# Block 1's opening: modulation chunks loaded in turn with x's tiles, and hT's row blocks scaled pair by pair

## The chip, the cores and the metric

The kernel runs on one core of one Trainium2 chip, in float32, with a batch of one. The metric is the device time of one execution in microseconds (us); lower is better.

## The reference, cut to what matters

Three different blocks are applied to x (1024 positions of 1024 features) one after the other. The change touches only the opening of the first:

```python
mod   = silu(c)     @ w_ada + b_ada     # c: 1024 numbers, w_ada: 1024 x 3072
mod_c = silu(c_ctx) @ w_ada + b_ada
shift, scale, gate = split(mod, 3)      # 1024 columns each; shift_c, scale_c likewise
hl = rmsnorm(x,   g) * (1 + scale)   + shift      # x:   1024 x 1024
hc = rmsnorm(ctx, g) * (1 + scale_c) + shift_c    # ctx:  256 x 1024
q, k, v, g_att = parts of hl @ w_in ;  kc, vc = parts of hc @ w_in
```

After it come a neighbourhood attention with short and long convolutions beside it, an output projection, and the second and third blocks.

## The kernel before, in words

Each engine (TensorE, VectorE, ScalarE, GpSimd and the SyncE queue that issues the loads) has its own instruction stream and runs it in order. The Python functions are named for the engine: `pe_modulate` and `pe_norm` write TensorE's stream, `dve_...` VectorE's, `act_...` ScalarE's, `pool_...` GpSimd's, `sp_...` SyncE's. Streams meet only through semaphores.

x lies in `xt` as 8 tiles of 128 positions x 1024 features. `hT` holds the normalized x transposed: 8 row blocks k of 128 features, each over all 1024 positions. `hcT` is the same for the context (8 blocks over 256 positions).

**Norm (L583 to L682)** takes a tile t through three steps k: ScalarE squares and sums it (L664); GpSimd makes the root (L687, L689) and VectorE scales the tile by it into one of two buffers (k = 1, L636); TensorE turns the 8 squares of 128 x 128 into two PSUM banks, h = 0 and 1 (k = 2, L618 by way of L368), and ScalarE empties both banks into hT (L671). `N.round(i, part)` runs step k = i - t for the tiles t = i-2, i-1, i, in this order; `finish` runs the rounds 8 and 9 that are left. PSUM banks are handed out from a ring of three (`pg`) and each use waits until the one before it is emptied; the modulation's products go to a ring of two wide banks (`pss`).

**The modulation's product.** `w_ada`'s first 2048 columns (shift and scale) come as 8 chunks of 256 columns (1 MB each) in four weight slots (`p.weight`, L227); a chunk's load waits on SyncE until TensorE is done with the chunk that held the slot (`sp_weights`, L298 to L306). `pe_modulate` (L1020) multiplies each chunk with silu(c) and silu(c_ctx) as the stationary operand, 8 matmuls of 128 x 256 at L1031 by way of L356; the results stand as 2 rows. Ahead of chunk i it does Norm's round i. When all chunks, tiles and the context are through, the two rows are copied to SBUF (VectorE L1061, ScalarE L1094), TensorE turns them into columns with 16 small transposes (L1043), VectorE adds the bias and makes scale times g and shift (L1065 to L1071), and VectorE scales the even row blocks of hT and hcT (L1077), ScalarE the odd ones (L1099).

**Order of the loads.** `sp_modulate` (L1112) issues x's 8 tiles (L1114), the 2 context tiles (L1116), the bias row of the gate broadcast to all partitions (L1117, needed after the projections), and then the modulation's 8 chunks (L305). `sp_project1` (L1213) issues two more weight chunks, waits for the whole of hT (L1215), and issues the 4 MB bias table `tb` into x's place (L1217).

**After the opening** `pe_project1` (L1132) multiplies hT with chunks of `w_in`: q, k, v and the attention's gate. Its first unit, in `pe_section_T` (L413), waits for all of hT (L421) and then takes 8 matmuls of 128 x 512, one for each row block k. The attention follows, where VectorE first waits for `tb` (L1321).

Of the kernel before, what the change touches and what calls it, by code (L numbers as in the profile page):

```python
# [17 lines left out]
D = 1024  # L18
S = 1024
NT = 8  # L20
# [392 lines left out]
def pe_section_T(p, s, T, name, src, cols, ready, hT=None, kt=KT, w=None):  # L413

    hT = p.hT if hT is None else hT
    w = w or p.weight(src, kt, cols)
    for c in range((cols + 127) // 128):
        n = min(128, cols - c * 128)
        for h in range(2):
            u = s.U[name, c, h] = p.g.next()  # L420
            T.wait_ge(*u.before)  # L421
            T.wait_ge(*w.there)
            T.all_of(ready)
            for k in range(kt):
                ins = mm(T, u.x[0:n, :], [(w.w[:, k, c * 128:c * 128 + n], hT[:, k, h * 512:h * 512 + 512])],
                         k == 0, k == kt - 1)
                if k < kt - 1:
                    yield
            ins.then_inc(*T.fill(u))
            if c * 128 + 128 >= cols and h == 1:  # L430
                w.done = u.full
            yield
# [188 lines left out]
def dve_norm(N, t, k, p, V):  # L621
# [5 lines left out]
    if k == N.steps - 2:  # L627
        q, b = p.sm[:, 8 + t:9 + t], N.bufs[t % 2]
        V.wait_ge(*N.s_root2.at(t + 1))
        V.all_of(N.wait)  # L630
        if t >= 2:
            V.wait_ge(*N.U[t - 2, 1].full)
        elif N.after is not None:
            V.wait_ge(*N.after.U[N.after.n - 2 + t, 1].full)
        if N.g is None:
            v.tensor_scalar(b, x, q, None, ALU.mult).then_inc(*V.give(N.s_scaled))  # L636
        else:
            V.all_of(N.loaded)
            v.scalar_tensor_tensor(b, x, q, N.g, ALU.mult, ALU.mult).then_inc(*V.give(N.s_scaled))
    if k == N.steps - 1 and N.pair:  # L640
        for h in range(2):
            u = N.U[t, h]
            high, low = [d[:, h * 4:h * 4 + 4, t, :] for d in N.dest]
            if N.spilled:
                V.wait_ge(*N.spilled[t])
            V.wait_ge(*N.s_high.at(2 * t + h + 1))
            v.tensor_tensor(low, split(u.x[:, :], 128), high.bitcast(F32), ALU.subtract).then_inc(*V.free(u))


def act_norm(N, t, k, p, A):  # L650
# [14 lines left out]
    if k == N.steps - 1:  # L665
        for h in range(2):
# [308 lines left out]
def block1(p):  # L975
    with ExitStack() as c1:
# [6 lines left out]
        s.modT = p.sb(c1, [128, 16, 2])  # L983
        s.ab = p.sb(c1, [128, 4, 8])
# [16 lines left out]
def modulate(p, s, c2):  # L1001
# [9 lines left out]
    s.Nc = Norm(p, "ctx", 2, s.ctx_in, lambda t: [s.t_ctx[t]], s.junk, bufs, s.hcT, after=s.N)  # L1011
    pe_modulate(p, s, p.lanes[0]["T"])
# [4 lines left out]
    s.ready = [p.lanes[0]["V"].prev, p.lanes[0]["A"].prev]  # L1017


def pe_modulate(p, s, T):  # L1020
    T.wait_ge(*p.t_const)
    cs2 = s.cs[:, :].rearrange("p (w k) -> p k w", w=2)
    for i in range(8):
        s.N.round(i, pe_norm, p, T)
        w = p.weight(p.a["w_ada"][0, :, i * 256:i * 256 + 256], KT, 256)
        if i % 4 == 0:
            u = s.U["rows", i // 4] = p.s.next()
            T.wait_ge(*u.before)
        T.wait_ge(*w.there)
        T.wait_ge(*s.s_silu.at(2))  # L1030
        mm(T, u.x[0:2, (i % 4) * 256:(i % 4) * 256 + 256],  # L1031
           [(cs2[:, k, :], w.w[:, k, :]) for k in range(KT)]).then_inc(*T.fill(u, i % 4 == 3))
        w.done = u.full
    s.N.finish(pe_norm, p, T)
    for t in range(2):
        s.Nc.round(t, pe_norm, p, T)
    s.Nc.finish(pe_norm, p, T)
    u = s.U["mod"] = p.g.next()
    T.wait_ge(*u.before)
    for q in range(2):  # L1040
        T.wait_ge(*s.U["rows", q].free)
    for n in range(16):
        ins = T.e.transpose(u.x[:, 2 * n:2 * n + 2], s.rows[:, n * 128:n * 128 + 128], p.ident[0:2, 0:2])  # L1043
    ins.then_inc(*T.fill(u))


def dve_modulate(p, s, V):
# [5 lines left out]
    for i in range(8):  # L1053
        s.N.round(i, dve_norm, p, V)
    s.N.finish(dve_norm, p, V)
    for t in range(2):
        s.Nc.round(t, dve_norm, p, V)
    s.Nc.finish(dve_norm, p, V)
    u = s.U["rows", 0]
    V.wait_ge(*u.full)  # L1060
    v.tensor_copy(s.rows[:, 0:1024], u.x[0:2, :]).then_inc(*V.free(u))  # L1061
    u = s.U["mod"]
    V.wait_ge(*u.full)
    bv = vec(p, "b_ada")[:, 0:16].unsqueeze(2).broadcast_to([128, 16, 2])
    v.tensor_tensor(s.modT[:, :, :], split(u.x[:, 0:32], 2), bv, ALU.add).then_inc(*V.free(u))  # L1065
    V.own()
    for w in range(2):
        v.tensor_copy(s.ab[:, 2 * w + 1, :], s.modT[:, 0:8, w]).then_inc(*V.step())
        v.tensor_scalar(s.ab[:, 2 * w, :], s.modT[:, 8:16, w], 1.0, None, ALU.add).then_inc(*V.step())
        V.own()  # L1070
        v.tensor_tensor(s.ab[:, 2 * w, :], s.ab[:, 2 * w, :], vec(p, "norm_g"), ALU.mult).then_inc(*V.give(s.s_ab))  # L1071
    V.own()
    V.wait_ge(*s.N.U[NT - 1, 1].free)
    V.wait_ge(*s.Nc.U[1, 1].free)
    for w, x in ((0, p.hT), (1, s.hcT)):
        for k in range(0, KT, 2):
            v.tensor_scalar(x[:, k, :], x[:, k, :], s.ab[:, 2 * w, k:k + 1], s.ab[:, 2 * w + 1, k:k + 1],  # L1077
                            ALU.mult, ALU.add).then_inc(*V.step())


def act_modulate(p, s, A):
# [4 lines left out]
    for i in range(8):  # L1086
        s.N.round(i, act_norm, p, A)
    s.N.finish(act_norm, p, A)
    for t in range(2):
        s.Nc.round(t, act_norm, p, A)  # L1090
    s.Nc.finish(act_norm, p, A)
    u = s.U["rows", 1]
    A.wait_ge(*u.full)
    a.activation(s.rows[:, 1024:2048], u.x[0:2, :], ACT.Copy).then_inc(*A.free(u))  # L1094
    A.wait_ge(*s.s_ab.at(2))
    A.wait_ge(*s.Nc.U[1, 1].free)
    for w, x in ((0, p.hT), (1, s.hcT)):
        for k in range(1, KT, 2):
            a.activation(x[:, k, :], x[:, k, :], ACT.Identity, scale=s.ab[:, 2 * w, k:k + 1],  # L1099
                         bias=s.ab[:, 2 * w + 1, k:k + 1]).then_inc(*A.step())  # L1100


def pool_modulate(p, s, G):
    for i in range(8):
        s.N.round(i, pool_norm, p, G)
    s.N.finish(pool_norm, p, G)
    for t in range(2):
        s.Nc.round(t, pool_norm, p, G)
    s.Nc.finish(pool_norm, p, G)


def sp_modulate(p, s, SP):  # L1112
    for t in range(NT):
        SP.e.dma_start(p.xt[:, t, :], p.a["x"][0, t * 128:t * 128 + 128, :]).then_inc(s.t_x[t][0], 16)  # L1114
    for t in range(2):
        SP.e.dma_start(s.ctx_in[:, t, :], p.a["ctx"][0, t * 128:t * 128 + 128, :]).then_inc(s.t_ctx[t][0], 16)  # L1116
    SP.e.dma_start(s.gate[:, :], p.a["b_ada"][0, 2 * D:3 * D].partition_broadcast(128)).then_inc(s.t_gate[0], 16)  # L1117
# [14 lines left out]
def pe_project1(p, s, T):  # L1132
    win = p.a["w_in"][0]
    for ch in range(2):
        run(pe_section_T(p, s, T, f"q{ch}", win[:, 1024 + ch * 256:1280 + ch * 256], 256, s.ready))
# [77 lines left out]
def sp_project1(p, s, SP):  # L1213
    p.sp_weights(p.wloaded + 2)
    SP.all_of(s.ready)  # L1215
    s.tb = p.xt[:, :, :].rearrange("p t (s c) -> p t s c", s=16)
# [3250 lines left out]
```

## Time and profile before

| | us |
|---|---|
| median of 3 runs | 3964.34 (3962.35 to 3966.89) |
| the profiled execution, its own time | 3950.24 |
| span in its trace | 3949.0 |
| TensorE busy in the span | 3643.7 (92%) |
| VectorE / ScalarE / GpSimd busy | 1657.2 / 1072.1 / 682.4 |
| mean granted TensorE clock | 0.962 |
| TensorE's first matmul | 21.83 |
| the first matmul of the projections | 78.47 |

The span runs from the first to the last instruction; the profiled execution took 1.24 us more than its span, and 14.1 us less than the median of the runs. A matmul of float32 shows as two records. Of TensorE there are two rows, its matmuls (PE) and its weight loads (PEld); the end of a matmul is modelled, so the starts of weight loads tell the pace.

### The profile page before, as it was taken

What the parts mean: (1) busy time and instruction counts of PE and PEld (TensorE: products, weight loads), DVE (VectorE), ACT (ScalarE), POOL (GpSimd) and SP (SyncE); (2) the same over time, 40 slices, a digit from 0 to 9 for tenths busy, and PEclk for the clock granted to TensorE, in tenths of its full rate; (3) what the DMA queues carried; (4) which work ended last, traced back from release to release, by engine and by line L of the source; (5) the groups of instructions that cost most, each with busy time, mean ns of one, the idle gap of its engine ahead of it and who ended that gap; (6) DMA issues with size and microseconds to landing.
All of it is one profiled execution on the core that took longest, in us unless ns stands there. A gap on an engine that the chain in (4) does not pass through costs nothing. (4 is left out here: it accounts for less than half of the span.)

```text
span 3949.0 us, 48559 instructions
## 1 busy us (share of the span) xinstructions
PE 3643.7 (92%) x20480; PEld 2916.4 (74%) x20480; DVE 1657.2 (42%) x2994; ACT 1072.1 (27%) x1997; POOL 682.4 (17%) x582
## 2 busy tenths in 40 slices
PE   6999988879988998999999999999989998899999
PEld 3486555548766756767889999998977886697789
DVE  1002444956157858932333333335544435213331
ACT  3001223233142333324331111114333232231331
POOL 0000000002221102103521111114411122221352
PEclk8999989989988999999999999999999999999999
DMA  6112000021101111213411111112111121111342
GB/s 230 32 33 64 11 11 11 1 99 54 50 22 27 38 34 53 63 45 127 146 65 54 43 54 43 44 43 75 34 46 46 41 54 41 46 44 46 93 155 102
DMA packets 228890, 229.08 MB, mean 58 GB/s; under 512 B 11696, under 2 KB 185920, under 8 KB 228544
## 3 DMA queue, kind: packets, MB, share of 16 engines
q1 hardware_dynamic: 214848, 200.79, 16.8%
q10 hardware_dynamic: 13824, 25.17, 1.7%
q8 instruction: 162, 2.65, 0.3%
q14 instruction: 56, 0.46, 0.0%
HBM read 188.18 MB, written 37.75 MB: 57 GB/s over the span
## 5 line engine op out<-in xcount | busy, mean ns | idle before, releaser
L356 PE MATMUL pg<-t,t 128*128 128x256 f32 (+1 forms) x7896 | 1485.7, 343 | 58.2 <-ACT t L772 18.1
L356 PEld LDWEIGHTS pg<-t,t 128*128 128x128 f32 x7896 | 1191.9, 193 | 265.1 <-issue 81.6
L356 PE MATMUL pg<-t 128*128 128x256 f32 (+4 forms) x5506 | 1198.2, 372 | 46.1 <-ACT t L1558 11.4
L356 PEld LDWEIGHTS pg<-t 128*128 128x128 f32 (+2 forms) x5506 | 846.8, 193 | 256.6 <-issue 148.4
L522 POOL TENSOR_TENSOR t<-t,t 128x1024 fp32r<-128x1024 f32 x136 | 323.6, 2389 | 1158.8 <-ACT t L514 1158.7
L356 PEld LDWEIGHTS po<-t 128*128 128x128 f32 (+2 forms) x2694 | 363.4, 192 | 72.7 <-issue 34.2
L356 PE MATMUL po<-t 128*128 128x64 f32 (+5 forms) x2694 | 391.0, 295 | 12.6 <-DVE t L1344 8.9
L368 PE MATMUL pg<-t 128*128 128x128 f32 x1160 | 188.4, 296 | 147.5 <-DVE t L2363 22.6
L368 PEld LDWEIGHTS pg<-t 128*128 128x128 f32 x1160 | 144.9, 151 | 235.5 <-issue 100.6
L356 PE MATMUL po<-t,t 128*128 128x512 f32 (+2 forms) x1512 | 297.9, 348 | 2.2 <-DVE t L850 1.3
L356 PEld LDWEIGHTS po<-t,t 128*128 128x128 f32 (+1 forms) x1512 | 235.1, 189 | 43.3 <-issue 6.4
L356 PE MATMUL pss<-t 64*128 64x256 f32 (+12 forms) x1296 | 231.1, 416 | 23.0 <-DMA t<-in_w_ada_dram 21.8
L356 PEld LDWEIGHTS pss<-t 64*128 64x128 f32 (+5 forms) x1296 | 117.9, 174 | 133.3 <-issue 112.3
L3012 POOL TENSOR_TENSOR t<-t 128x512 fp32r<-128x512 f32 x64 | 82.9, 1295 | 599.2 <-ACT t L2995 599.2
L2263 DVE TENSOR_SCALAR_CACHE_REDUCE t<-t 128x384 bf16<-128x384 f32 (+5 forms) x198 | 180.5, 940 | 1.6
L514 ACT ACTIVATE t<-t 128x1024 fp32r<-128x1024 f32 x136 | 140.0, 1044 | 143.1 <-DMA t<-in_w_out_dram 81.9
L1792 POOL TENSOR_TENSOR t<-t,t 128x544 fp32r<-128x544 f32 x1 | 1.4, 1371 | 814.2 <-ACT t L1787 814.2
L2968 DVE TENSOR_TENSOR t<-t,pg 128x256 f32<-128x256 f32 x192 | 80.2, 419 | 144.7 <-PE pg L356 144.6
L2956 DVE TENSOR_TENSOR t<-t 128x512 f32<-128x512 f32 x64 | 45.0, 702 | 224.3 <-ACT t L2991 224.3
L2827 ACT ACTIVATE t<-t 128x1024 fp32r<-128x1024 f32 x64 | 66.3, 1050 | 203.1 <-PE pg L356 203.1
L687 POOL TENSOR_SCALAR t<-t 128x1 f32<-128x1 f32 (+3 forms) x107 | 37.9, 354 | 463.0 <-ACT t L664 120.0
L2946 DVE TENSOR_TENSOR t<-t 128x1024 fp32r<-128x1024 f32 x62 | 83.7, 1352 | 52.7 <-ACT t L2827 52.7
(387 smaller groups left out, 2642.5 us busy)
## 6 DMA issues: line engine op xcount, KB each, us to landing
t<-in_w_in_dram SPq DMA_DIRECT2D x100, 512.0 KB, 4.2
t<-in_w_ff_dram SPq DMA_DIRECT2D x32, 1024.0 KB, 5.3
gates_between<-t ACTq DMA_DIRECT2D x96, 256.0 KB, 2.3
t<-gates_between SPq DMA_DIRECT2D x96, 256.0 KB, 2.8
t<-in_w_in_dram SPq DMA_DIRECT2D x15, 1024.0 KB, 5.4
t<-in_w_ada_dram SPq DMA_DIRECT2D x12, 1024.0 KB, 6.5
t<-in_x_dram SPq DMA_DIRECT2D x16, 512.0 KB, 8.3
x_between<-t SPq DMA_DIRECT2D x16, 512.0 KB, 2.6
```

Source lines behind the costliest of these rows:

```text
L356: ins = T.e.matmul(out, a, b, start=start and i == 0, stop=stop and i == n - 1, skip_group_check=True)
L368: ins = T.e.transpose(u.x[:, n * 128:n * 128 + 128], b, p.ident[:, :])
L514: A.e.activation(p.high[:, i, 0:n], p.raw[:, i, 0:n], ACT.Copy).then_inc(*A.give(p.s_whigh))
L522: G.e.tensor_tensor(p.low[:, i, 0:n], p.raw[:, i, 0:n], p.high[:, i, 0:n].bitcast(F32), ALU.subtract).then_inc(*G.give(p.s_wlow))
L687: G.e.tensor_scalar(out, sums, 1.0 / n, eps, ALU.mult, ALU.add).then_inc(*G.step())
L1792: G.e.tensor_tensor(ki.low[:, :, :], ki.raw[:, :, :], ki.high[:, :, :].bitcast(F32), ALU.subtract).then_inc(*G.give(ki.s_low))
L2263: V.e.tensor_scalar(q.unread[x][k % 2][:, 0:(i + 1) * 128], s.sc[i][:, :], than, 0.0, op, ALU.add, accum_out=q.count[:, i - 2:i - 1]).then ...
L2827: A.e.activation(mlp_part(s, i)[0], w.w[:, :, (i % 2) * n:(i % 2) * n + n], ACT.Copy).then_inc(*A.give(s.s_high))
L2946: v.tensor_tensor(lo, w.w[:, :, (i % 2) * n:(i % 2) * n + n], hi.bitcast(F32), ALU.subtract).then_inc(*V.give(s.s_split))
L2956: v.tensor_tensor(b, b, b, ALU.mult).then_inc(*V.step())
L2968: v.tensor_tensor(xs, xs, u.x[:, 0:256], ALU.add).then_inc(*V.free(u))
L3012: G.e.tensor_tensor(half(s.al, c, h), s.tmp[n % 2], half(s.ah, c, h).bitcast(F32), ALU.subtract).then_inc(*G.give(s.s_act))
```

## The change

Five things change.

1. `sp_modulate` issues the loads in turn: chunk 0, x0 and x1, chunk 1, x2 and x3, chunk 2, x4 and x5, chunk 3, x6 and x7, the two context tiles, then the other chunks as slots come free. The gate's bias row goes to `sp_project1`, behind the wait for all of hT.
2. The chunks come in the order `ADA`, shift and scale columns in turn, so that two chunks complete the shift and scale of two row blocks of hT. Each pair c has its own copy of rows to SBUF (step R, VectorE, 2 x 512), 4 small transposes (first half of M, TensorE), and bias, scale and shift (second half of M, VectorE, three small operations).
3. One list `START` is the order of the steps of all engines: W (a chunk's product), N and C (rounds of Norm for x and the context), R, M, and A (row blocks 2c on VectorE and 2c+1 on ScalarE of hT and hcT are scaled). A0, A1 and A2 stand ahead of the last chunk's R3 and M3.
4. In Norm's last step (where `pair` is not set: this opening alone) ScalarE empties only bank h = 0, VectorE bank h = 1.
5. The first q section waits for each row block just ahead of its matmul.

```diff
@@ -420,8 +420,8 @@
             u = s.U[name, c, h] = p.g.next()
             T.wait_ge(*u.before)
             T.wait_ge(*w.there)
-            T.all_of(ready)
             for k in range(kt):
+                T.all_of(ready[k] if ready and isinstance(ready[0], list) else ready)
                 ins = mm(T, u.x[0:n, :], [(w.w[:, k, c * 128:c * 128 + n], hT[:, k, h * 512:h * 512 + 512])],
                          k == 0, k == kt - 1)
                 if k < kt - 1:
@@ -637,6 +637,10 @@
         else:
             V.all_of(N.loaded)
             v.scalar_tensor_tensor(b, x, q, N.g, ALU.mult, ALU.mult).then_inc(*V.give(N.s_scaled))
+    if k == N.steps - 1 and not N.pair:
+        u = N.U[t, 1]
+        V.wait_ge(*u.full)
+        v.tensor_copy(tiled(N.dest)[:, 4:8, t, :], split(u.x[:, :], 128)).then_inc(*V.free(u))
     if k == N.steps - 1 and N.pair:
         for h in range(2):
             u = N.U[t, h]
@@ -663,7 +667,7 @@
         A.own()
         a.activation(N.junk, x, ACT.Square, accum_out=p.sm[:, 8 + t:9 + t]).then_inc(*A.give(N.s_sq2))
     if k == N.steps - 1:
-        for h in range(2):
+        for h in range(2 if N.pair else 1):
             u = N.U[t, h]
             A.wait_ge(*u.full)
             dest = (N.dest[0] if N.pair else tiled(N.dest))[:, h * 4:h * 4 + 4, t, :]
@@ -980,8 +984,8 @@
         s.aT, s.cT = [p.sb(c1, [128, 2, S]) for _ in range(2)]
         s.kcT = p.sb(c1, [128, 4, 256])
         s.vc = p.sb(c1, [128, 2, 512])
-        s.modT = p.sb(c1, [128, 16, 2])
-        s.ab = p.sb(c1, [128, 4, 8])
+        s.modT = p.sb(c1, [128, 4, 8])
+        s.ab = p.sb(c1, [128, 4, 4])
         s.gate = p.sb(c1, [128, D])
         s.t1024 = p.sb(c1, [128, 2, 1024])
         t512b = s.t512b = p.sb(c1, [128, 1024])
@@ -1009,39 +1013,53 @@
     bufs = [s.t1024[:, q, :] for q in range(2)]
     s.N = Norm(p, "x", NT, p.xt, lambda t: [s.t_x[t]], s.junk, bufs, p.hT)
     s.Nc = Norm(p, "ctx", 2, s.ctx_in, lambda t: [s.t_ctx[t]], s.junk, bufs, s.hcT, after=s.N)
+    s.s_rows, s.s_moved = p.sig("modulation_rows"), p.sig("modulated_by_scalar")
+    s.ready = [[] for k in range(KT)]
     pe_modulate(p, s, p.lanes[0]["T"])
     dve_modulate(p, s, p.lanes[0]["V"])
     act_modulate(p, s, p.lanes[0]["A"])
     pool_modulate(p, s, p.lanes[0]["G"])
     sp_modulate(p, s, p.sp)
-    s.ready = [p.lanes[0]["V"].prev, p.lanes[0]["A"].prev]
+ADA = (0, 4, 1, 5, 2, 6, 3, 7)
+START = [s.split(".") for s in ("W.0 N.0 N.1 W.1 R.0 N.2 N.3 W.2 M.0 N.4 N.5 W.3 R.1 N.6 N.7 W.4 M.1 N.8 N.9 C.0 W.5 R.2 "
+                                "C.1 C.2 W.6 M.2 C.3 A.0 A.1 W.7 A.2 R.3 M.3 A.3").split()]
 def pe_modulate(p, s, T):
     T.wait_ge(*p.t_const)
     cs2 = s.cs[:, :].rearrange("p (w k) -> p k w", w=2)
-    for i in range(8):
-        s.N.round(i, pe_norm, p, T)
-        w = p.weight(p.a["w_ada"][0, :, i * 256:i * 256 + 256], KT, 256)
-        if i % 4 == 0:
-            u = s.U["rows", i // 4] = p.s.next()
+    for step, n in START:
+        n = int(n)
+        c = n // 2 if step == "W" else n
+        if step == "N":
+            s.N.round(n, pe_norm, p, T)
+        if step == "C":
+            s.Nc.round(n, pe_norm, p, T)
+        if step == "W":
+            w = p.weight(p.a["w_ada"][0, :, ADA[n] * 256:ADA[n] * 256 + 256], KT, 256)
+            if n % 2 == 0:
+                u = s.U["rows", c] = p.s.next()
+                T.wait_ge(*u.before)
+            T.wait_ge(*w.there)
+            T.wait_ge(*s.s_silu.at(2))
+            u = s.U["rows", c]
+            mm(T, u.x[0:2, (n % 2) * 256:(n % 2) * 256 + 256],
+               [(cs2[:, k, :], w.w[:, k, :]) for k in range(KT)]).then_inc(*T.fill(u, n % 2 == 1))
+            w.done = u.full
+        if step == "M":
+            u = s.U["mod", c] = p.g.next()
             T.wait_ge(*u.before)
-        T.wait_ge(*w.there)
-        T.wait_ge(*s.s_silu.at(2))
-        mm(T, u.x[0:2, (i % 4) * 256:(i % 4) * 256 + 256],
-           [(cs2[:, k, :], w.w[:, k, :]) for k in range(KT)]).then_inc(*T.fill(u, i % 4 == 3))
-        w.done = u.full
-    s.N.finish(pe_norm, p, T)
-    for t in range(2):
-        s.Nc.round(t, pe_norm, p, T)
-    s.Nc.finish(pe_norm, p, T)
-    u = s.U["mod"] = p.g.next()
-    T.wait_ge(*u.before)
-    for q in range(2):
-        T.wait_ge(*s.U["rows", q].free)
-    for n in range(16):
-        ins = T.e.transpose(u.x[:, 2 * n:2 * n + 2], s.rows[:, n * 128:n * 128 + 128], p.ident[0:2, 0:2])
-    ins.then_inc(*T.fill(u))
+            T.wait_ge(*s.U["rows", c].free)
+            for q in range(4):
+                ins = T.e.transpose(u.x[:, 2 * q:2 * q + 2], s.rows[:, c * 512 + q * 128:c * 512 + q * 128 + 128],
+                                    p.ident[0:2, 0:2])
+            ins.then_inc(*T.fill(u))
 def dve_modulate(p, s, V):
@@ -1050,32 +1068,35 @@
     V.wait_ge(*p.t_const)
     V.wait_ge(*s.s_silu.at(2))
     v.tensor_copy(s.csb[:, :, :], s.cs[:, 0:8].unsqueeze(2).broadcast_to([128, 8, 128])).then_inc(*V.give(s.s_csb))
-    for i in range(8):
-        s.N.round(i, dve_norm, p, V)
-    s.N.finish(dve_norm, p, V)
-    for t in range(2):
-        s.Nc.round(t, dve_norm, p, V)
-    s.Nc.finish(dve_norm, p, V)
-    u = s.U["rows", 0]
-    V.wait_ge(*u.full)
-    v.tensor_copy(s.rows[:, 0:1024], u.x[0:2, :]).then_inc(*V.free(u))
-    u = s.U["mod"]
-    V.wait_ge(*u.full)
-    bv = vec(p, "b_ada")[:, 0:16].unsqueeze(2).broadcast_to([128, 16, 2])
-    v.tensor_tensor(s.modT[:, :, :], split(u.x[:, 0:32], 2), bv, ALU.add).then_inc(*V.free(u))
-    V.own()
-    for w in range(2):
-        v.tensor_copy(s.ab[:, 2 * w + 1, :], s.modT[:, 0:8, w]).then_inc(*V.step())
-        v.tensor_scalar(s.ab[:, 2 * w, :], s.modT[:, 8:16, w], 1.0, None, ALU.add).then_inc(*V.step())
-        V.own()
-        v.tensor_tensor(s.ab[:, 2 * w, :], s.ab[:, 2 * w, :], vec(p, "norm_g"), ALU.mult).then_inc(*V.give(s.s_ab))
-    V.own()
-    V.wait_ge(*s.N.U[NT - 1, 1].free)
-    V.wait_ge(*s.Nc.U[1, 1].free)
-    for w, x in ((0, p.hT), (1, s.hcT)):
-        for k in range(0, KT, 2):
-            v.tensor_scalar(x[:, k, :], x[:, k, :], s.ab[:, 2 * w, k:k + 1], s.ab[:, 2 * w + 1, k:k + 1],
-                            ALU.mult, ALU.add).then_inc(*V.step())
+    for step, n in START:
+        c = n = int(n)
+        if step == "N":
+            s.N.round(n, dve_norm, p, V)
+        if step == "C":
+            s.Nc.round(n, dve_norm, p, V)
+        if step == "R":
+            u = s.U["rows", c]
+            V.wait_ge(*u.full)
+            v.tensor_copy(s.rows[:, c * 512:c * 512 + 512], u.x[0:2, 0:512]).then_inc(*V.free(u))
+        if step == "M":
+            u, m = s.U["mod", c], s.modT[:, c, :]
+            V.wait_ge(*u.full)
+            for q in range(2):
+                bv = vec(p, "b_ada")[:, 8 * q + 2 * c:8 * q + 2 * c + 2].unsqueeze(2).broadcast_to([128, 2, 2])
+                v.tensor_tensor(split(m[:, 4 * q:4 * q + 4], 2), split(u.x[:, 4 * q:4 * q + 4], 2), bv, ALU.add).then_inc(
+                    *(V.free(u) if q else V.step()))
+            V.own()
+            gv = vec(p, "norm_g")[:, 2 * c:2 * c + 2].unsqueeze(2).broadcast_to([128, 2, 2])
+            v.scalar_tensor_tensor(split(s.ab[:, c, :], 2), split(m[:, 4:8], 2), 1.0, gv, ALU.add, ALU.mult
+                                   ).then_inc(*V.give(s.s_ab))
+        if step == "A":
+            V.own()
+            V.wait_ge(*s.N.U[NT - 1, 0].free)
+            V.wait_ge(*s.Nc.U[1, 0].free)
+            for w, x in ((0, p.hT), (1, s.hcT)):
+                v.tensor_scalar(x[:, 2 * c, :], x[:, 2 * c, :], s.ab[:, c, w:w + 1], s.modT[:, c, w:w + 1],
+                                ALU.mult, ALU.add).then_inc(*V.step())
+            s.ready[2 * c].append(V.prev)
 def act_modulate(p, s, A):
@@ -1083,38 +1104,45 @@
     A.wait_ge(*p.t_vec)
     a.activation(s.cs[:, 0:8], vec(p, "c"), ACT.Silu).then_inc(*A.give(s.s_silu))
     a.activation(s.cs[:, 8:16], vec(p, "c_ctx"), ACT.Silu).then_inc(*A.give(s.s_silu))
-    for i in range(8):
-        s.N.round(i, act_norm, p, A)
-    s.N.finish(act_norm, p, A)
-    for t in range(2):
-        s.Nc.round(t, act_norm, p, A)
-    s.Nc.finish(act_norm, p, A)
-    u = s.U["rows", 1]
-    A.wait_ge(*u.full)
-    a.activation(s.rows[:, 1024:2048], u.x[0:2, :], ACT.Copy).then_inc(*A.free(u))
-    A.wait_ge(*s.s_ab.at(2))
-    A.wait_ge(*s.Nc.U[1, 1].free)
-    for w, x in ((0, p.hT), (1, s.hcT)):
-        for k in range(1, KT, 2):
-            a.activation(x[:, k, :], x[:, k, :], ACT.Identity, scale=s.ab[:, 2 * w, k:k + 1],
-                         bias=s.ab[:, 2 * w + 1, k:k + 1]).then_inc(*A.step())
+    for step, n in START:
+        c = n = int(n)
+        if step == "N":
+            s.N.round(n, act_norm, p, A)
+        if step == "C":
+            s.Nc.round(n, act_norm, p, A)
+        if step == "A":
+            A.wait_ge(*s.s_ab.at(c + 1))
+            A.wait_ge(*s.N.U[NT - 1, 1].free)
+            A.wait_ge(*s.Nc.U[1, 1].free)
+            A.own()
+            for w, x in ((0, p.hT), (1, s.hcT)):
+                a.activation(x[:, 2 * c + 1, :], x[:, 2 * c + 1, :], ACT.Identity, scale=s.ab[:, c, 2 + w:3 + w],
+                             bias=s.modT[:, c, 2 + w:3 + w]).then_inc(*A.step())
+            s.ready[2 * c + 1].append(A.prev)
 def pool_modulate(p, s, G):
-    for i in range(8):
-        s.N.round(i, pool_norm, p, G)
-    s.N.finish(pool_norm, p, G)
-    for t in range(2):
-        s.Nc.round(t, pool_norm, p, G)
-    s.Nc.finish(pool_norm, p, G)
+    for step, n in START:
+        if step == "N":
+            s.N.round(int(n), pool_norm, p, G)
+        if step == "C":
+            s.Nc.round(int(n), pool_norm, p, G)
 def sp_modulate(p, s, SP):
-    for t in range(NT):
-        SP.e.dma_start(p.xt[:, t, :], p.a["x"][0, t * 128:t * 128 + 128, :]).then_inc(s.t_x[t][0], 16)
+    def x(*ts):
+        for t in ts:
+            SP.e.dma_start(p.xt[:, t, :], p.a["x"][0, t * 128:t * 128 + 128, :]).then_inc(s.t_x[t][0], 16)
+    p.sp_weights(1)
+    x(0, 1)
+    p.sp_weights(2)
+    x(2, 3)
+    p.sp_weights(3)
+    x(4, 5)
+    p.sp_weights(4)
+    x(6, 7)
     for t in range(2):
         SP.e.dma_start(s.ctx_in[:, t, :], p.a["ctx"][0, t * 128:t * 128 + 128, :]).then_inc(s.t_ctx[t][0], 16)
-    SP.e.dma_start(s.gate[:, :], p.a["b_ada"][0, 2 * D:3 * D].partition_broadcast(128)).then_inc(s.t_gate[0], 16)
     p.sp_weights()
@@ -1131,8 +1159,9 @@
 def pe_project1(p, s, T):
     win = p.a["w_in"][0]
+    s.ready, by_rows = [e for events in s.ready for e in events], s.ready
     for ch in range(2):
-        run(pe_section_T(p, s, T, f"q{ch}", win[:, 1024 + ch * 256:1280 + ch * 256], 256, s.ready))
+        run(pe_section_T(p, s, T, f"q{ch}", win[:, 1024 + ch * 256:1280 + ch * 256], 256, s.ready if ch else by_rows))
     for ch in range(2):
         w = p.weight(win[:, 1536 + ch * 256:1792 + ch * 256], KT, 256)
         run(pe_section_T(p, s, T, f"k{ch}", None, 256, s.ready, w=w))
@@ -1213,6 +1242,7 @@
 def sp_project1(p, s, SP):
     p.sp_weights(p.wloaded + 2)
     SP.all_of(s.ready)
+    SP.e.dma_start(s.gate[:, :], p.a["b_ada"][0, 2 * D:3 * D].partition_broadcast(128)).then_inc(s.t_gate[0], 16)
     s.tb = p.xt[:, :, :].rearrange("p t (s c) -> p t s c", s=16)
     SP.e.dma_start(s.tb, p.a["tb"]).then_inc(s.t_tb[0], 16)
     p.sp_weights()
```

## Rows read from the trace of the kernel before

**Rows 1.** Page: TensorE's granted clock, in tenths, in 40 equal slices of the span.
```profile
PEclk8999989989988999999999999999999999999999
```

**Rows 2.** Windows: busy us and instructions by engine; last PEclk, DMA share, GB/s.
```profile
21.80:59.70 37.90, 37.87 (x192) 17.46 (x192) 4.52 (x6) 14.72 (x27) 4.45 (x12) 1.00 0.74 235
59.70:78.40 18.70, 5.51 (x32) 5.05 (x32) 7.83 (x18) 12.94 (x19) 1.72 (x4) 0.57 0.00 0
78.40:190.00 111.60, 111.53 (x271) 52.40 (x272) 5.27 (x8) 4.56 (x8) 0.00 (x0) 0.98 0.24 85
190.00:328.00 138.00, 138.00 (x623) 118.14 (x622) 5.37 (x12) 10.58 (x27) 0.00 (x0) 1.00 0.10 31
```

**Rows 3.** Timeline of the start: start us, us, engine, line, operation, idle before.
```profile
1.22 4.24 SPq L1114 DMA_DIRECT2D t<-in_x_dram  x8
...
5.34 1.06 ACT L664 ACTIVATE t<-t 128x1024 f32<-128x1024 f32 x1 [2.21 <-DMA t<-in_x_dram]
...
21.83 8.53 PE L356 MATMUL pss<-t 128*2 128x256 f32 x32 [21.83 <-DMA t<-in_w_ada_dram]
...
24.77 5.08 PEld L356 LDWEIGHTS pss<-t 128*2 128x2 f32 x24 [0.30 <-issue]
```

**Rows 4.** Timeline of one round of a tile's transposes and a chunk's product.
```profile
34.85 0.86 PEld L368 LDWEIGHTS pg<-t 128*128 128x128 f32 x8 [0.44 <-issue]
34.85 1.09 PE L368 MATMUL pg<-t 128*128 128x128 f32 x8
...
35.87 3.11 PEld L356 LDWEIGHTS pss<-t 128*2 128x2 f32 x16 [0.17 <-issue]
...
39.42 0.86 PEld L368 LDWEIGHTS pg<-t 128*128 128x128 f32 x8 [0.44 <-issue]
```

**Rows 5.** Timeline of the opening's end.
```profile
63.45 3.67 PE L368 MATMUL pg<-t 128*128 128x128 f32 x16 [3.75 <-DVE t L636]
...
68.79 1.83 PE L1043 MATMUL pg<-t 2*128 2x2 f32 x16 [1.67 <-ACT t L1094]
70.67 0.19 DVE L1065 TENSOR_TENSOR t<-pg,t 128x32 f32<-128x32 f32 x1 [4.68 <-PE pg L1043]
...
71.73 6.60 ACT L1099 ACTIVATE t<-t 128x1024 f32<-128x1024 f32 x8 [3.08 <-DVE t L1071]
...
78.47 32.02 PE L356 MATMUL pg<-t 128*128 128x512 f32 x69 [7.84 <-ACT t L1099]
```

**Rows 6.** Windows of the loads: x's tiles in the first, chunks of w_ada in the second.
```profile
8.00:16.00 8.00, 0.00 (x0) 0.00 (x0) 1.05 (x2) 0.00 (x0) 0.91 (x2) 1.00 1.02 417
...
22.00:30.00 8.00, 8.00 (x32) 2.84 (x30) 0.00 (x0) 0.00 (x0) 0.00 (x0) 1.00 1.10 348
```

**Rows 7.** SyncE's timeline: the issue of the first two chunk loads.
```profile
6.95 7.42 SPq L305 DMA_DIRECT2D t<-in_w_ada_dram  x2
```

**Rows 8.** Groups by form: VectorE and ScalarE operations that the change moves or resembles.
```profile
L636 DVE TENSOR_SCALAR t<-t 128x1024 f32<-128x1024 f32 x10 | 7.5, 754 | 53.4 <-POOL t L689 53.4
...
L1344 DVE COPY t<-pg 128x512 f32<-128x512 f32 x64 | 44.1, 689 | 119.8 <-PE pg L368 119.8
...
L1077 DVE TENSOR_SCALAR t<-t 128x1024 f32<-128x1024 f32 x4 | 3.0, 809 | 0.0
L1077 DVE TENSOR_SCALAR t<-t 128x256 f32<-128x256 f32 x4 | 1.4, 410 | 0.0
```

**Rows 9.** Windows at the first q unit: half clock, then full.
```profile
78.40:82.80 4.40, 4.33 (x5) 1.85 (x6) 0.00 (x0) 0.00 (x0) 0.00 (x0) 0.50 0.90 324
82.90:100.00 17.10, 17.10 (x41) 7.56 (x40) 0.69 (x1) 0.60 (x1) 0.00 (x0) 1.00 0.75 284
```

**Rows 10.** Windows around short idle stretches of TensorE, and one long chopped stretch.
```profile
564.00:566.00 2.00, 0.87 (x4) 0.87 (x5) 1.04 (x2) 0.60 (x2) 0.00 (x0) 0.53 0.00 0
...
622.00:624.00 2.00, 0.13 (x1) 0.14 (x2) 1.75 (x4) 1.04 (x2) 0.00 (x0) 1.00 0.01 4
...
1195.00:1228.00 33.00, 23.99 (x98) 20.83 (x99) 19.16 (x56) 6.47 (x15) 1.22 (x2) 0.51 0.10 30
```

## The prediction

> **What bounds the kernel now.** I read the windows by stage first, then the timeline of the opening, then prices in the groups by form. From 21.8 to 59.7 us TensorE is busy 37.87 of 37.90 us; from 59.7 to 78.4 only 5.51 of 18.70, at a granted clock of 0.57; in the projections that follow (78.4 to 328) it is busy 111.53 of 111.60 and 138.00 of 138.00 us [rows 2]. Before 21.8 it does nothing: the first product waits for the first chunk of w_ada, which stands in the stream behind 8 tiles of x, the context and the gate's row [rows 3]. So the opening costs two idle stretches of TensorE, 21.8 us at its head and some 13 us at its tail, and since TensorE is full behind it, each microsecond by which the first q unit starts earlier is one off the kernel, until something else is late there.
>
> **Loads.** In the stream x's tiles move at 417 GB/s and chunks at 348 [rows 6]: 0.52 MB in 1.26 us, 1.05 MB in 3.01 us. With 0.58 MB moved by 4.0 us (0.095 MB of it vec; an x tile, 0.62 MB with vec, was used at 5.34, about 1.2 us after the stream had passed it [rows 3]), chunk 0 passes at 5.6 and lands at 6.8; chunk 1 stands behind x0 and x1: 5.6 + 2.5 + 3.0 + 1.2 = 12.3. Chunk 0 could land between 5.6 (no lag) and 8.3 (the lag twice, and a slower start). The whole new order (5.25 MB of x and context, 8.4 MB of chunks) would end at about 2.2 + 12.6 + 24.1 + 1.2 = 40. SyncE's own hold-up in issuing (7.42 us for the first two chunks [rows 7]) came while 1.5 MB or more was still under way, so it starves nothing: nothing for it.
>
> **TensorE's work.** A chunk takes 3.55 us (35.87 to 39.42), a tile's transposes 1.02 (34.85 to 35.87) [rows 4]. Chunks 0 and 1 took 8.53 us where 7.1 would do: they began at half clock, 8 of the weight loads taking 3 us and the other 24 5.08 [rows 3]. Now chunk 0 alone pays that: 6.8 + 3.55 + 1.45 = 11.8, before chunk 1 is there at 12.3. From there:
> - 7 chunks at 3.55 = 24.9
> - 10 tiles (8 of x, 2 of the context) at 1.02 = 10.2
> - M0 to M2, 4 transposes each: 16 took 1.83 us [rows 5], so 0.46 and about 0.15 of turning round: 3 x 0.6 = 1.8
>
> **A new wait, four times.** Two tiles now follow each other on TensorE without a chunk between them, and the second needs its scaled buffer. VectorE scales tile t+1 behind its new job in the same round, the copy of bank 1 of tile t, and that copy waits for tile t's transposes. Chain from the start of tile t: transposes end at 1.09 [rows 4], the copy takes 0.69 (128x512 out of PSUM), the scaling 0.754 [rows 8], two handovers of about 0.05: 2.66 us, where the next tile could start at 0.86. That is 1.8 x 4 = 7.2 us. Squares and roots are ready long before, and ScalarE, which sheds half its copies, is late nowhere; nothing for it. The least it could be is 0, if the copy were not in the way, which the order of the stream rules out; the most about 2.4, with M's three small operations (0.5) in front too.
>
> **Context.** VectorE does R2, which waits for chunk 5, ahead of scaling context tile 0, which TensorE wants right behind chunk 5: 0.69 (512 columns, priced by the same 128x512 copy) + 0.75 + 0.2 = 1.6 us. Bounds 0.8 and 2.2.
>
> **The tail.** Behind the last tile's transposes VectorE has: copy 0.95 with its wait, A0 to A2 at 0.81 + 0.41 each [rows 8] = 3.7, then R3. That is 4.65, while chunk 7 ends after 3.75; so R3 is 0.9 late. Then R3 0.7, M3 0.6, and the q unit may begin: 5.95 after the last tile, 2.4 more than the chunk's 3.55. A3 costs nothing: VectorE's 0.5 of small operations and ScalarE's 1.2 for row block 7 lie beside q's first six matmuls at 0.86 us. If that cover were gone it would be 1.8. Before, both scalings stood ahead of q, 6.60 us [rows 5].
>
> **Sum.** 12.3 + 24.9 + 10.2 + 1.8 + 7.2 + 1.6 + 2.4 = 60.4 for the first q matmul, against 78.47 [rows 5]: 18.1 us.
>
> **The clock.** Before, TensorE stood still from 59.7, fell to 0.50 and stayed there until 82.8, with only 16 transposes of tiles and 16 small ones between; 4.4 us of the q unit ran at half clock [rows 9], 2.2 us lost. Now it is hardly idle before q: 2.2 us more, 20.3 in all. Against this, six new short gaps of 1 to 1.8 us. Gaps of about 2 us elsewhere went both ways: around 563 the clock fell (0.53 in the next stretch), around 623, with TensorE busy 0.13 of 2 us, it stayed 1.00 [rows 10]. One fall costs about what it did at q, 2.2 us. I take 1.5 us, most gaps harmless; ends 0 and 11 (five falls).
> The Trainium skill ("TensorE: Matmul & The Clock Gate", section "HAM oscillation") speaks against the change: it tells of a kernel whose bursts of matmuls were parted by waits for loads, and whose clock fell at every one. By that rule the sum would take the upper end of this term, and the gain would be 9 us; the row at 623 does not bear it out for gaps as short as these.
>
> **Moved, costing nothing.** The gate's row (0.5 MB) and `tb` (4 MB) are issued after hT is ready, at about 63 now; `tb` is first used in the attention, beyond the full stretch that ends at 328 [rows 2]. Without that cover they would cost their 15 us of transfer. The two q chunks are issued when chunks 4 and 5 are done, at about 38 and 47; the first lands by 44, before 60. Steps queued behind new waits on SyncE: only these. After 78.4 TensorE has no idle time for 250 us that could swallow the gain.
>
> **Forecast.** 20.3 - 1.5 = 18.8 us. The profiled execution, 3950.24, would become 3931.4; it stands 14.1 below the median of the runs, and the same step from the median gives 3964.34 - 18.8 = **3945.5 us**.
>
> **Rivals.**
> 1. *More than that:* the waits between paired tiles hardly show, since VectorE gets round to the scaling early. For: VectorE is idle most of the opening (4.52 of 37.9 us busy [rows 2]). Against: its stream is in order. 20.3 + 7.2 = 27.5, so 3937. Chance 0.08.
> 2. *The clock falls at nearly every gap* (the rule above): 11 us of the 20.3 are gone, 3955. For: the fall near 564. Against: the gap near 623, and 3.55 us of dense work between gaps. Chance 0.18.
> 3. *Slower, by the clock held down:* TensorE stays at half clock through the opening, because gaps come too often for it to rise. Place: chunk 1 to the first q unit. For: from 1195 to 1228 the clock was 0.51 for 33 us with TensorE busy 23.99 of 33, in bursts with 1 us between them [rows 10]. Against: it rose within 4.4 us of unbroken matmuls [rows 9], and a chunk and a tile at half clock are over 8 us unbroken. Price: 24.9 + 10.2 + 1.8 again = 36.9; 36.9 - 18.1 = 18.8 slower, 3983. It decides once more than 20.3 x 2 = 41 us of the new opening run at half clock instead of full. Chance 0.05.
> 4. *No change:* the gain is eaten where I don't see it, by loads (chunks would have to come at 220 GB/s instead of 348 to push the last one past 54, where I have it needed, and farther to matter fully) or by the many later falls of the clock (slices of 8 and 9 in [rows 1]) coming to lie worse. 3964. Chance 0.07.
>
> **Numbers.** The forecast has 0.62, and 0.08, 0.18, 0.05, 0.07 go to the rivals. Faster by over 0.2% (7.9 us, about what a measurement of this kernel can tell from no change): 0.62 + 0.08 + 0.18 = 0.88. Within: 0.07. Slower: 0.05. The range leaves out rivals 3 and 4 and the far ends: from 3936 (no waits between tiles) to 3956 (clock falling at each gap, or a late chunk 0 and the upper bounds of the small terms, 1.5 + 2.4 + 0.6, with two falls more).
>
> **What would show it.** Right: first product near 7 us and second near 12; between paired transposes gaps of 1.6 to 1.8 us put down to VectorE's L636; the wait of context tile 0 on the same; q's first matmul near 60 to 62, without a wait of its own for row blocks 2 to 7; clock 1.00 in the opening; the stretch behind q unchanged but shifted. Wrong: chunks waiting on loads after chunk 2, a clock of 0.5 for more than 10 us, q later than 68, or a stretch behind 328 that is longer than before by several us.

## The result and the profile after

The changed kernel took 3932.93 us (median of 4 runs, 3930.19 to 3936.66), the kernel before 3963.35 beside it (4 runs, 3955.06 to 3966.89): ratio 0.9929, 95% interval 0.9916 to 0.9943. That is 30.4 us less, where 18.8 were forecast, and 3 us below the range's lower end of 3936. The profiled execution took 3934.01 us, its span 3932.7: only 16.3 us under the span before. So the medians and the two traces disagree by 14 us on the same change, and the experiments below are as much about that as about the opening.

The windows of the changed kernel (columns as in [rows 2]), from the first product to the first q matmul, and in the projections behind it:

```profile
7.20:58.50 51.30, 42.58 (x224) 20.62 (x224) 20.83 (x39) 21.63 (x35) 7.74 (x20) 1.00 0.80 276
58.50:66.00 7.50, 7.50 (x20) 3.42 (x20) 1.53 (x5) 3.06 (x5) 0.00 (x0) 1.00 0.50 164
...
180.00:306.00 126.00, 126.00 (x586) 110.91 (x585) 4.25 (x10) 9.96 (x26) 0.00 (x0) 1.00 0.11 34
```

Against [rows 2] the head is 14.6 us shorter, the tail of 18.7 us at 0.57 is gone, and the granted clock is 1.00 throughout, q's first unit included ([rows 9] had 0.50 there). The clock's column doesn't show the start, though: TensorE's first dozen weight loads stand 0.43 us apart and those behind 12.24 us 0.2 us apart, so chunk 0 ran mostly at half pace while the row says 1.00. The kernel before began at half pace too ([rows 3] and the prediction). The timeline of the opening, TensorE and VectorE:

```profile
7.27 9.45 PE L356 MATMUL pss<-t 128*2 128x256 f32 x32 [7.27 <-DMA t<-in_w_ada_dram]
...
16.65 1.09 PE L368 MATMUL pg<-t 128*128 128x128 f32 x8
16.76 0.68 DVE L1080 COPY t<-pss 2x512 f32<-2x512 f32 x1 [5.37 <-PE pss L356]
...
17.78 0.69 DVE L643 COPY t<-pg 128x512 f32<-128x512 f32 x1 [0.34 <-PE pg L368]
...
18.39 0.74 DVE L636 TENSOR_SCALAR t<-t 128x1024 f32<-128x1024 f32 x1
...
19.19 1.09 PE L368 MATMUL pg<-t 128*128 128x128 f32 x8 [1.44 <-DVE t L636]
...
52.15 1.09 PE L368 MATMUL pg<-t 128*128 128x128 f32 x8
...
57.41 0.67 DVE L1080 COPY t<-pss 2x512 f32<-2x512 f32 x1
...
58.23 0.38 PE L1060 MATMUL pg<-t 2*128 2x2 f32 x4 [1.44 <-DVE t L1080]
...
58.53 17.00 PE L356 MATMUL pg<-t 128*128 128x512 f32 x39
```

Read it downwards from 16.65: tile 0's transposes, VectorE's copy of its second bank (17.78), only then the scaling of tile 1 (18.39), and tile 1's transposes at 19.19. That is the new wait as forecast. All waits of TensorE in the opening (us in total, times, longest):

```profile
PE pss L356 <- DMA t<-in_w_ada_dram: 7.3, 1, 7.3
PE pg L368 <- DVE t L636: 7.2, 5, 1.4
PE pg L1060 <- DVE t L1080: 1.4, 1, 1.4
```

No chunk but the first is waited for. The line of the attention that uses `tb` ran from its first use to its last, before and after:

```profile
L1323 DVE TENSOR_TENSOR pss<-pss,t x64: 689/733/767, 331.2 to 784.4; 128x512 f32<-128x512 f32 x32, 128x576 f32<-128x576 f32 x32
```
```profile
L1353 DVE TENSOR_TENSOR pss<-pss,t x64: 689/733/767, 309.1 to 761.4; 128x512 f32<-128x512 f32 x32, 128x576 f32<-128x576 f32 x32
```

The opening gave 22.1 us (first use at 309.1 instead of 331.2), and 23.0 are there at the last use. By the end of these two traces 16.3 are left.

### The profile page after: what moved, and what is told of

Read it like the earlier page. It is cut to its first block and busy times, and to the rows that moved or that the text cites. A ratio compares the mean times of both kernels' runs of the same rounds, so it can differ in the third digit from the quotient of the medians.

```text
span 3932.7 us, 48567 instructions
## 1 busy us (share of the span) xinstructions
PE 3646.9 (93%) x20480; PEld 2916.5 (74%) x20480; DVE 1666.3 (42%) x3012; ACT 1066.1 (27%) x1986; POOL 680.4 (17%) x582
## 5 line engine op out<-in xcount | busy, mean ns | idle before, releaser
L356 PE MATMUL po<-t 128*128 128x64 f32 (+5 forms) x2694 | 393.1, 296 | 12.6 <-DVE t L1374 8.9
```

The lines of the kernel that those rows point to most:

```text
L356: ins = T.e.matmul(out, a, b, start=start and i == 0, stop=stop and i == n - 1, skip_group_check=True)
```

## The experiments

**1. The two kernels again.** No edit.

> The kernel before once more, as its own yardstick. Theory A (the change gains what the first q unit gains in the opening, about 22 us from 3963, and the rest of the difference is scatter of the clock's falls behind 330 us): time within 0.2% of the kernel before, but its trace differs from the first one behind 330 us by up to 15 us, with half-clock stretches in other places, and nothing differs before 330 us. Theory B (the change gains a further 8 us behind the opening, reproducibly): the traces of the kernel before agree with each other stage by stage within 2 us.

> The changed kernel once more. Theory A: about 22 us (0.56%) faster than the kernel before, at the low end of the first interval, ratio 0.9940 to 0.9950; first q matmul at 58.5 us, behind 784 us scatter of several us either way. Theory B: 30 us (0.76%) faster again, ratio 0.9918 to 0.9930.

Measured: the kernel before against itself 0.9999 (0.9983 to 1.0015), 3950.1 to 3967.15 us in 12 runs; the changed kernel 0.9940 (0.9921 to 0.9959). The new trace of the kernel before has a span of 3965.8 us, 16.8 more than the first. It is 1.0 us ahead at 330 and 1.1 at 784, then falls behind. The stretch from the second block's last norm to the start of the gated linear attention, in the first and in the new trace of the same kernel:

```profile
2766.00:3433.00 667.00, 613.42 (x3710) 511.50 (x3709) 289.11 (x520) 200.31 (x514) 149.66 (x133) 0.96 0.15 43
```
```profile
2770.00:3449.00 679.00, 621.44 (x3709) 518.88 (x3708) 288.93 (x520) 200.60 (x514) 149.65 (x133) 0.95 0.15 42
```

The same instructions, the same busy time on VectorE, ScalarE and GpSimd within 0.3 us, and 8 us more on TensorE: its granted clock was lower here. In slices of 3 us the clock falls 12 times in this stretch of the first trace and 16 times in the new one. From 1147 to 1686 it was 0.93 against 0.94, and 5 us went. That is the scatter, and one profile against one profile can be 16 us off on this kernel. Theory A's picture of the traces holds. The time doesn't decide between the theories: 22 us (0.9944) and 30 us (0.9924) both lie inside the second interval.

**2. What holds TensorE in the opening.** VectorE's round reversed (`after_scale_first`); the changed kernel with both banks on ScalarE again, step A waiting for both (`after_scalar_copies`); and R and M moved behind the rounds as well (`best1`):

```diff
# after_scale_first: VectorE's rounds take the youngest tile first
-            s.N.round(n, dve_norm, p, V)
+            s.N.round_back(n, dve_norm, p, V)
# best1: this, the same for s.Nc.round, and
-START = "W.0 N.0 N.1 W.1 R.0 N.2 N.3 W.2 M.0 N.4 N.5 W.3 R.1 N.6 N.7 W.4 M.1 N.8 N.9 C.0 W.5 R.2 C.1 C.2 W.6 M.2 C.3 A.0 A.1 W.7 A.2 R.3 M.3 A.3"
+START = "W.0 N.0 N.1 W.1 N.2 N.3 R.0 W.2 N.4 N.5 M.0 W.3 N.6 N.7 R.1 W.4 N.8 N.9 C.0 M.1 W.5 C.1 C.2 R.2 W.6 C.3 M.2 A.0 A.1 W.7 R.3 A.2 M.3 A.3"
# after_scalar_copies
-        for h in range(2 if N.pair else 1):
+        for h in range(2):          # ScalarE; VectorE's copy in dve_norm removed
```

> The changed kernel with one edit: in a round of Norm VectorE scales the next tile ahead of the copy of the tile before. Theory of the waits (the four gaps of 1.44 us between paired transposes come from the copy that stands ahead of the scaling): two of the gaps, behind R, shrink to about 0.7, the two behind M to about 0.4 us; first q matmul 3 to 4 us earlier, at about 55; time 3 to 4 us less than the changed kernel. Rival (the gap is the transposes' own turn-round or a bank of PSUM not yet empty): gaps stay at 1.44 and q stays at 58.5.

> The changed kernel with part 4 undone: ScalarE empties both banks and VectorE none. If the copy ahead of the scaling is what TensorE waits for, the gaps between paired tiles shrink as they did when the scaling came first, to 0.4 behind R and 0.2 behind M, and the first q matmul is at 54.5 to 55 instead of 58.5: the move of the copies to VectorE costs 4 us rather than gaining anything. Rival (ScalarE is then late with squares or banks, which is what the move was needed for): gaps of over 1 us put down to ScalarE's copies or to the squares, q at 58 or later.

> The changed kernel with the scaling ahead of the copy, and VectorE's R and M steps placed behind the rounds of Norm that follow them, so that nothing stands in front of a scaling that TensorE waits for. If TensorE's order of work is the limit: the gaps between paired tiles, the one ahead of context tile 0 and most of the one ahead of M3 are gone, 8 to 9 us, first q matmul at 50. If the loads become the limit: chunk 4 lands at about 32 and stops it there, first q matmul at 52 to 54, with a wait on the load of a chunk.

Measured: with the scaling first the first q matmul is at 54.5; the waits behind R are 0.41 and behind M 0.16 us, and chunk 4 is waited for, 0.81 us. With the copies on ScalarE it is at 54.8, with the same small waits and none for a chunk:

```profile
18.96 1.09 PE L368 MATMUL pg<-t 128*128 128x128 f32 x8 [0.41 <-DVE t L636]
...
25.13 1.09 PE L368 MATMUL pg<-t 128*128 128x128 f32 x8 [0.17 <-DVE t L636]
```

Two different edits that take the copy out of the scaling's way give the same 4 us, so the copy was the cause, and moving it to VectorE (part 4 of the change) cost about 4 us of the opening: all waits on L636 together fell from 7.2 to 2.6 us in both. In `best1` all transposes run in pairs without a gap and q starts at 51.2, now with 2.01 us of waiting for chunk 4, behind which the product still took 3.62 us, as at full clock:

```profile
27.12 2.00 PE L368 MATMUL pg<-t 128*128 128x128 f32 x16
31.13 3.62 PE L356 MATMUL pss<-t 128*2 128x256 f32 x16 [2.01 <-DMA t<-in_w_ada_dram]
```

The loads have become the limit at one place. Times, in the order of the three texts: 0.9933 (0.9910 to 0.9955), 0.9927 (0.9904 to 0.9949) and 0.9914 (0.9895 to 0.9932) of the kernel before. Beside the changed kernel's 0.9940 the first two don't resolve 4 us; that cost is read from the openings, where the first use of `tb` too comes at 305.0 and 305.3 instead of 309.1.

**3. The fifth chunk ahead of the context.** To `best1`:

```diff
     x(6, 7)
+    p.sp_weights(5)
     for t in range(2):
```

> The version with the scaling ahead of the copy and R and M behind the rounds, with the fifth chunk's load issued ahead of the two context tiles. If the wait of 2.0 us for chunk 4 is only its place in the stream: the wait is gone, first q matmul at 49.2 instead of 51.2, 2 us less. Rival: context tiles now come late for C0 or C1, or chunk 5 waits instead, and q stays at 51.

Measured: q at 49.22, no wait for chunk 4 left; all of TensorE's waits (of the two for loads, the second is 0.24 us, for chunk 1):

```profile
PE pss L356 <- DMA t<-in_w_ada_dram: 7.1, 2, 6.9
PE pg L1064 <- DVE t L1084: 0.9, 1, 0.9
```

Ratio 0.9904 (0.9887 to 0.9921), and 0.9913 (0.9893 to 0.9932) when taken again, medians of 3921 and 3922 us, faster than both kernels. Its opening is the shortest; its time can't be told from that of `best1` (3922).

**4. Parts of the change alone.** The old steps with the loads in turn; the new steps with the old loads (x, context, then the chunks; the gate's row stays where the change put it, so the first product comes at 19.5 and not at 21.8); the new kernel with A0 to A3 behind M3 and q waiting for all of hT.

```diff
# before_loads_in_turn (in the kernel before)
-    for t in range(NT):
-        SP.e.dma_start(p.xt[:, t, :], ...)
+    for q in range(4):
+        p.sp_weights(q + 1)
+        for t in (2 * q, 2 * q + 1):
+            SP.e.dma_start(p.xt[:, t, :], ...)
# after_old_loads
-    p.sp_weights(1)
-    x(0, 1)
...
+    x(0, 1, 2, 3, 4, 5, 6, 7)
# after_scaled_at_end
-... W.6 M.2 C.3 A.0 A.1 W.7 A.2 R.3 M.3 A.3
+... W.6 M.2 C.3 W.7 R.3 M.3 A.0 A.1 A.2 A.3
-    ... s.ready if ch else by_rows
+    ... s.ready
```

> The kernel before with one part of the change: only the order of the loads (chunks in turn with x's tiles, the old order of columns, the old steps). If head and tail of the opening are separate gains: first product at 7, chunk 1 at 12.3, then rounds of 4.57 us with waits for the loads of chunks 2, 3 and 4, the last x tile's transposes end at 51.4 instead of 59.7, the tail of 18.8 us is as before with the same fall of the clock, first q matmul at 70: 8 us less (0.2%). Rival (the head's 14.6 us come through whole, because loads keep up): first q matmul at 64.

> The changed kernel with the old order of loads: x and context first, then the chunks. The first product is back at 21.8, everything behind chunk 1 as in the changed kernel: first q matmul at 72, at full clock from its start, so 6 us of start and 2 us of clock are left of the 22: 8 us less than before (0.2%), 14 us more than the changed kernel. Rival (new steps gain nothing without the loads in turn): q at 78 and no change.

> The changed kernel with one part undone: the row blocks are scaled only after the last chunk, and the q section waits for all of hT. Theory of the tail: VectorE's four blocks take 4.9 us and ScalarE's 7.2 behind M3, so the first q matmul is at 65.9 instead of 58.5, TensorE is idle for 7 us ahead of it, its clock falls and the first q unit loses up to 2.2 us more: 7 to 9.6 us slower than the changed kernel. Rival (scaling was hidden anyway): no change.

Measured: loads alone, first q matmul at 72.4, ratio 0.9989 (0.9973 to 1.0006): 6 us in the opening, too little for its interval. With one tile's work for each chunk instead of two, TensorE catches up with the stream and waits 6.7 us for chunks 1 to 4, most of it for chunk 4, which stands behind x6, x7, the context and the gate's row:

```profile
33.09 5.79 PE L356 MATMUL pss<-t 128*2 128x256 f32 x16 [4.76 <-DMA t<-in_w_ada_dram]
...
39.83 3.62 PE L356 MATMUL pss<-t 128*2 128x256 f32 x16
```

The product behind this gap of 4.76 us took 5.79 us instead of 3.62, and the granted clock had fallen:

```profile
29.00:35.00 6.00, 1.91 (x5) 0.60 (x6) 0.75 (x1) 1.16 (x3) 0.74 (x2) 0.64 1.10 357
```

New steps alone: q at 69.7 and at full clock, ratio 0.9979 (0.9965 to 0.9993). The first use of `tb` comes 5.3 us earlier with the loads alone, 10.9 with the steps alone, 22.1 with both. So the two parts help each other, and the traces show one reason: loads alone bring the first product 14.3 us forward and then lose 6.7 in waits for chunks and 2.2 in the slow product, and with the new steps no chunk behind the first is waited for. Scaling at the end: q at 63.4, 4.9 us later than in the changed kernel and not 7.4 (ScalarE began its blocks at 54.1, while chunk 7 was multiplied, and ended at 61.3, before VectorE, whose four took 4.65 us from 58.48), with a clock of 0.72 in q's first 6.6 us:

```profile
63.38 20.95 PE L356 MATMUL pg<-t 128*128 128x512 f32 x44 [5.41 <-DVE t L1097]
...
63.40:70.00 6.60, 6.60 (x11) 2.87 (x12) 0.00 (x0) 0.00 (x0) 0.00 (x0) 0.72 0.86 318
```

The first use of `tb` comes 6.6 us later, ratio 0.9956 (0.9939 to 0.9972).

**5. Is there something behind the opening?** The mean time less the first use of `tb`, called the remainder below, was lower for the early versions than for the late ones. The version `best2`, held back by 28 memsets of 1024 columns on GpSimd ahead of the first load; and two kernels again.

```diff
# best2_delayed, in setup
+    for i in range(28):
+        g.e.memset(p.hT[:, i % 8, :], 0.0).then_inc(*g.step())
+        g.own()
+    p.sp.wait_ge(*g.prev)
     p.sp.e.dma_start(p.vt[:, :], p.a["vec"]).then_inc(p.t_vec[0], 16)
```

> The fastest version so far with its whole start held back by about 29 us (28 memsets of 1024 columns on GpSimd ahead of the first load; nothing else changed), so that its first q matmul comes at about 78, as in the kernel before. So far the mean time less the attention's first use of the table at 300 to 331 us was 3621 us for the fastest versions and 3627 for the slowest. Chance: it is 3624 for all, and this one comes to about 3953 with no trend. Place in time (something behind the opening is slower the later it comes): the remainder is 3627 as for the kernel before, time 3957 to 3958. Structure (a version with an early q has something shorter behind the opening whatever its place): the remainder stays at 3621, time 3950.

> The fastest version again, to narrow its interval: by its opening alone 31.4 us less than the kernel before (3926); so far it measured 36.8 less with an uncertainty of 1.8. Chance: near 3925 now. Something real behind the opening: near 3921 again.

> The changed kernel again, for its mean: 22.5 us by its opening; so far 24.9 with an uncertainty of 1.5. Chance: 3934 to 3936. Something real behind the opening: 3931 to 3933.

Measured: ratios 0.9987 (0.9977 to 0.9997), 0.9913 (0.9893 to 0.9932) and 0.9937 (0.9922 to 0.9952). The delayed version has q at 77.5, `tb` first used at 328.1, mean of its 12 runs 3956.4, remainder 3628.3. All 71 runs of the kernel before, over the comparisons, have a mean of 3958.2 and a standard deviation of 7.0: remainder 3627.5 from the mean first use at 330.7. The changed kernel's 16 runs: mean 3933.7, deviation 4.3, remainder 3624.9. `best2`'s 10: 3922.2, deviation 7.9, remainder 3622.3. By deviations over the root of the run counts the errors are 0.8 to 1.4 us for the first three and 2.5 for the last. By these figures the version with the new structure, put in the old place, has the old remainder, which speaks against structure; chance and place are not told apart, for the differences to the kernel before are 2.6 and 5.2 us with errors of 1.4 and 2.6. The two repeats don't settle it: `best2_again` has a mean of 3923.2, between its two forecasts, and `after_third` 3935.7, where chance had it.

Pooling hides something, though. The kernel before has means of 3958.4 (29 runs), 3954.9 (21) and 3960.9 (17) in the three later comparisons, and these differ by more than their errors of 1.3 to 1.5. Each comparison by itself makes the changed kernel worth 29.0, 26.5 and 25.2 us (errors 2.9, 2.3 and 2.3), where its opening gave 22; `best2` 34.4 (error 2.1) where the opening gave 31; `best1` 36.8 (error 2.1) where it gave 29; the delayed one 4.4 (error 1.9) where it gave 2.6. So these early versions gain 3 to 8 us more than their openings, and the late one hardly does (1.8, within its error). Against it, the three parts of experiment 4 gain 2.7, 7.8 and 13.5 us (errors 2.3 to 2.9) where their openings gave 4.8, 10.4 and 15.0. Something real behind the opening is thus likelier than the pooled figures say, but no trace names a stage in which it happens, and it stays open.

## Why the prediction was wrong, and where it was right

**The mechanism was right, step by step; the size and the yardstick were off.** First product at 7.27 (forecast 6.8). Chunk 1 was not waited for, since chunk 0's product ended at about 13.1 (16.65 less the 3.55 of one chunk); in `best1`, which began earlier, it was waited for until 12.28, where 12.3 was forecast. Five waits on L636, 7.2 us together (four of 1.8 and one of 1.6 were forecast, 8.8). q at 58.5 (forecast 60.4). Half clock in q's first unit gone: the unit's first copy begins 7.17 us after its first matmul (58.53 to 65.70) where it took 9.31 (78.47 to 87.78), 2.1 us against 2.2 forecast. SyncE, `tb`, the gate's row and A3 cost nothing, as said.

Three things make up the difference between the forecast and the measured time:
- **The sum of the opening, 1.9 us.** The step of a paired tile was 2.54 us, and I had charged 2.82: the wait was counted from 0.86 while the tile was priced at 1.02, a double count of 0.16, and the chain itself is 0.12 shorter. Four times 0.28 is 1.1. M costs 0.33 and not 0.6 (0.8 over three); the context 0.1 less; the tail is 6.4 from the last tile's start, not 7.0; against these, tile 0's transposes began 0.8 later than forecast (16.65 for 15.85: chunk 0 landed 0.5 later, and more of it ran at half clock).
- **The clock, 1.5 us.** The term "I take 1.5 us" was nothing: through five gaps of 1.4 us the granted clock stayed 1.00, and the products behind them took 3.62 us each, in this trace and in those of all versions with such gaps. In the openings it fell only at long gaps: at the 4.76 us and in the tails of experiment 4. The Trainium skill's picture of bursts parted by waits for loads ("TensorE: Matmul & The Clock Gate", section "HAM oscillation") fits the 4.76 us gap. The waits that it tells of are longer than 1.4 us, so the prediction stretched it when it put this rule on its own short gaps.
- **The yardstick, which decided.** 18.8 + 1.9 + 1.5 = 22.2 is, within 0.1, what the opening gave. The step of the prediction that failed is "the same step from the median gives 3964.34 - 18.8": the median of 3 runs was taken as fixed, and the range covered the change alone. Single runs of the kernel before reach from 3944.2 to 3977.2, and the mean of 71 is 3958.2, 6.1 us below the yardstick. The forecast of 3945.5 missed 3932.93 by 12.6 us: 6.1 of the yardstick, 3.4 of the opening and the clock, 2.3 by which the pooled means differ by more than the opening, and 0.8 between this median and the changed kernel's mean. A mean of three runs with a deviation of 7.0 is uncertain by 4 us; a lower end that allowed for this would have been at 3932 and held 3932.93.

Against the pooled means the change is worth 3958.2 - 3933.7 = 24.5 us (0.62%), against the runs beside it 25 to 29. The opening accounts for 22.2 of this by the traces; the rest is left open in experiment 5. That the forecast of the opening came so near is in part luck: its terms came true one by one within about 1 us each, but chunk 0's late start offset 0.8 of their errors.

The rivals: the clock held down and the fall at each gap did not occur, nor was the gain eaten by loads. The gain of 27.5 without waits came near the measured 30 and was not the cause: the waits were there, 7.2 us, and taking most of them away brought q forward by 4 us more.

## What to carry to other kernels

When a helper's work moves to an in-order engine, look at what that engine does next for the same consumer: here a copy of 0.69 us, moved to the idler engine, stood ahead of a scaling that TensorE waited for, and cost 4 us of the opening. Put the operation that someone waits for first, and what isn't needed yet (the copy that only empties a bank, the rows' copies, M's small operations) behind it. Ask also whether one part of a change alone would show anything; here each gave a quarter to a half of what they gave together. And before a forecast of half a percent, take the scatter of the kernel's own runs into the range, and compare runs with the runs taken beside them.

## What was unexpected in the hardware

One kernel's executions differ by up to 33 us (3944.2 to 3977.2, 71 runs), and two traces of it show where: the same instructions, with the same busy time on the other engines, took 667 and 679 us in one stretch at granted clocks of 0.96 and 0.95. Idle gaps of 1.4 us in the opening left the clock at 1.00 each time, and behind one of 2.01 us the product took its 3.62 us; a gap of 4.76 us lowered it, and so did the idle stretch of 5.4 us ahead of q when the scaling stood at the end (0.72 in the 6.6 us behind it). In the trace of the kernel before, gaps of 2.35 us went both ways: the clock fell in the one that ended at 565 and not in the one that ended at 624 [rows 10].
